# A third batch's pages loaded by GpSimd, a value slab and half a weight matrix loaded by quarters inside the compression

### What is the reference?

```python
kc = compress_rows(kc_rows, pe_k, w1_k, w2_k)          # hidden = gelu(rows @ w1), then @ w2
vc = compress_rows(vc_rows, pe_v, w1_v, w2_v)
o_cmp, p_cmp = compressed_attention(q_raw, qpos, kc, vc)
idx, valid = select_blocks(p_cmp, qpos, n_sel)
o_sel = selected_attention(q_rot, qpos, kb, vb, idx, valid)   # blocks out of pages of the pool
o_a = dilated_attention_sample(qa, ka_buf, va_buf)            # 1024 cached rows of each batch
o = jnp.concatenate([o_a, gate_branches(gl, o_cmp, o_sel, o_win)], axis=-1)
x = layer_norm(DN_ALPHA * x + o @ w_o, ln1_g, ln1_b)
```

### What does the change do?

The third batch's pages (batch 2) were issued by ScalarE, two in each of four steps from step 26 on; now GpSimd issues all eight, ahead of its 24 gate loads, and counts them on a semaphore of their own. The second value slab was one transfer behind the last unit's products; now it goes in four quarters, each once TensorE has read the weights that lie there. The second half of the output weights was the last load of the attention's queue; now its quarters go behind those of the value slab. The remaining lines move semaphores between lists and adapt the counts that are waited for.

```diff
-def load_sel_pages(eng, t, d, s, b, places=range(PAGES)):
+def load_sel_pages(eng, t, d, s, b, done=None):
-    for p in places:
+    for p in range(PAGES):
         r = eng.value_load(t.ptab[0:1, b * PAGES + p:b * PAGES + p + 1], min_val=0, max_val=79)
         eng.dma_start(t.pages[b % 3][:, p].rearrange("p a n -> p (a n)"),
-                      d.sel_pool[bass.ds(r, 1)].rearrange("a p n -> p (a n)")).then_inc(s[f"ld_pg{b % 3}"], 16)
+                      d.sel_pool[bass.ds(r, 1)].rearrange("a p n -> p (a n)")).then_inc(s[done or f"ld_pg{b % 3}"], 16)
...
             load_sel_pages(sp, t, d, s, 1)
-            sp.wait_ge(s["cmp_hid"], 2 * NUC)
-            sp.dma_start(t.va[:, 1].rearrange("p j n -> p (j n)"), d.a_v[1]).then_inc(s["ld_v1"], 16)
+            wo = t.big[:].rearrange("p (k n) -> p k n", k=KD)
+            for j in range(4):
+                rows_used(sp, NUC - 1, j)
+                sp.dma_start(t.va[:, 1, 2 * j:2 * j + 2].rearrange("p j n -> p (j n)"), d.a_v[1][:, 1024 * j:1024 * (j + 1)]).then_inc(s["ld_v1"], 16)
+                sp.dma_start(wo[:, 4 + j], d.w_o[:, 4 + j]).then_inc(s["ld_wo1"], 16)
...
+            gp.wait_ge(s["p_scores"], NU)
+            load_sel_pages(gp, t, d, s, 2, "ld_third")
             gp.wait_ge(s["out0"], 16 * 7)
...
                     prompt(u, j)
-                    if 4 * u + j >= CHOICE and 4 * u + j < CHOICE + 4:
-                        if 4 * u + j == CHOICE:
-                            act.wait_ge(s["p_scores"], NU)
-                        load_sel_pages(act, t, d, s, 2, range(2 * (4 * u + j - CHOICE), 2 * (4 * u + j - CHOICE) + 2))
...
-                    x = b - NB
-                    if x == 0:
-                        sp.wait_ge(s["s_scores"], chunk(b - 2, 3) + 1)
-                    for k in range(4 * x, 4 * x + 4, 2):
-                        sp.dma_start(wo[:, k:k + 2], d.w_o[:, k:k + 2]).then_inc(s[f"ld_wo{x}"], 16)
+                    sp.wait_ge(s["s_scores"], chunk(b - 2, 3) + 1)
+                    for k in range(0, 4, 2):
+                        sp.dma_start(wo[:, k:k + 2], d.w_o[:, k:k + 2]).then_inc(s["ld_wo0"], 16)
...
                 vals(b)
-            keys(NB + 1)
```

More of the change, by code:

```diff
@@ L1118, in sel_scores @@
             def sel_scores(b):
-                pe.wait_ge(s[f"ld_pg{b % 3}"], 16 * PAGES * (b // 3 + 1))
+                if b == 2:
+                    pe.wait_ge(s["ld_third"], 16 * PAGES)
+                else:
+                    pe.wait_ge(s[f"ld_pg{b % 3}"], 16 * PAGES * (b // 3 + (b % 3 < 2)))
                 o = [chunk_begin(b, 4 + x) for x in range(2)]
@@ L1150, in values @@
                 pe.wait_ge(s["s_turned_out"], 4 * b + 4)
-                pe.wait_ge(s[f"ld_v{q}"], 64 * (b // 2 + 1))
+                pe.wait_ge(s[f"ld_v{q}"], 64 * (b // 2 + 1) + 48 * q)
                 if b >= 2:
@@ L1186, in first_outputs @@
                 wo = t.big[:].rearrange("p (k n) -> p k n", k=KD)
-                pe.wait_ge(s[f"ld_wo{part}"], 32)
+                pe.wait_ge(s[f"ld_wo{part}"], 32 if part == 0 else 64)
                 for h in range(2):
@@ L2289 @@
 turned turned_out turned_act rope_c cmp_pg0 cmp_pg1 cmp_bias cmp_turn cmp_hid cmp_gelu cmp_second cmp_done""".split()
-SEMS = """s_turned ptab ca gs ld_ka0 ld_ka1 ld_pg0 ld_pg1 ld_pg2 ld_v0 ld_v1 kept diag p_scores p_masked p_max p_cmax p_csum p_exp p_rec p_fac
+SEMS = """s_turned ptab ca gs ld_ka0 ld_ka1 ld_pg0 ld_pg1 ld_pg2 ld_third ld_v0 ld_v1 kept diag p_scores p_masked p_max p_cmax p_csum p_exp p_rec p_fac
 p_turned p_turned_out p_pv diag_zero p_q p_weighed p_OT s_scores s_read s_max s_exp s_rec s_fac s_turned_out s_pv
@@ L2293 @@
 ld_wq3 ln_sum ln_st ln_mean ln_var ln_root ln_fac ln_scaled ln_lg
-ln_l ln_rg ln_r top topr topb top2 ixf be ber beb bei pr128 pair pair_v bf g_sub g_exp g_den g_fin id_eq id_mul id_sum
+ln_l ln_rg ln_r bei pr128 pair pair_v bf g_sub g_exp g_den g_fin id_eq id_mul id_sum
 id_turn id_out split y_done ld_u0 ld_u1 ld_v20 ld_v21 ld_ln2 y_low u_hi u_lo v_hi v_lo h_mm gelu hw hw_hi hw_lo y_mm c_mm
 W_out onehot zero iota_in st_y""".split()
-LATE_SEMS = """o_mm x_turn x_out x_hi x_lo q_mm q_out sc_mm sc_out x1_twice ld_g0 ld_g1 ld_g2 ld_g3 dots dots_kept n_gelu values st_w0 st_w1 ld_w0 ld_w1
+LATE_SEMS = """top topr topb top2 ixf be ber beb o_mm x_turn x_out x_hi x_lo q_mm q_out sc_mm sc_out x1_twice ld_g0 ld_g1 ld_g2 ld_g3 dots dots_kept n_gelu values st_w0 st_w1 ld_w0 ld_w1
 ld_p0 ld_p1 ld_p2 ld_p3 ld_e0 ld_e1 hp_mm hp_out st_h0 st_h1 ld_h0 ld_h1 gelu_p""".split()
```

### What did one profiled run look like?

One profiled execution on the slowest core, in us unless ns is written; L12 is line 12 of the kernel. 1 busy time (PEld: TensorE's weight loads), 2 busy tenths in 40 slices (PEclk: granted clock), 3 DMA queues, 4 the chain that ended last, 5 costly groups with the idle time before them and its releaser, 6 DMA issues.

```text
span 1310.3 us, 25938 instructions
## 1 busy us (share of the span) xinstructions
PE 1264.3 (96%) x8436; PEld 1075.5 (82%) x8436; DVE 974.5 (74%) x2220; ACT 575.5 (44%) x1067; POOL 307.4 (23%) x521
## 2 busy tenths in 40 slices
PE   9999999889899999999999999999999999999996
PEld 6889888855556678799988988988988988998985
DVE  3666566266604799999988788788788888888886
ACT  4644666254411211143345445445445445545553
POOL 0003230400004588501112122112122222222201
PEclk9999999999999999999999999999999999999998
DMA  8655764579959697759859999999998998998962
GB/s 288 225 163 168 249 224 175 178 279 401 402 211 361 243 334 261 245 192 282 246 177 328 317 321 310 310 323 308 308 327 301 326 318 304 322 318 303 318 193 93
DMA packets 164384, 358.80 MB, mean 274 GB/s; under 512 B 49234, under 2 KB 99090, under 8 KB 160594
## 3 DMA queue, kind: packets, MB, share of 16 engines
q1 hardware_dynamic: 133410, 241.46, 54.5%
q0 software_dynamic: 25424, 111.37, 24.1%
q10 hardware_dynamic: 5472, 4.98, 1.2%
HBM read 341.56 MB, written 53.35 MB: 301 GB/s over the span
## 4 chain that ended last, share of the span: by engine, by line
PE 50%; DVE 4%; issue 2%; DVEq 1%; ACT 1%; POOLq 0%; POOL 0%; ACTq 0%
PE psum L1932 26%; PE psum L1921 7%; PE psum L1920 7%; PE psum L1919 7%; PE psum L1437 2%; PE psum L1945 2%; DVE gated_i L2080 2%; DVE v_lo L2093 0%; DVEq L2080 0%; ACT v_hi L2001 0%; DVE OT L2076 0%; DVE ln_bn L1364 0%; DVE x L1358 0%; DVE gated_lo L2129 0%; DVE x L1387 0%
## 5 line engine op out<-in xcount | busy, mean ns | idle before, releaser
L1921 PE MATMUL psum<-x_hi,u_lo 128*128 128x256 f32 x760 | 215.1, 283 | 0.0
L1920 PE MATMUL psum<-x_lo,u_hi 128*128 128x256 f32 x760 | 215.0, 283 | 0.0
L1919 PE MATMUL psum<-x_hi,u_hi 128*128 128x256 f32 x760 | 214.6, 282 | 0.0
L2093 DVE TENSOR_TENSOR v_lo<-big,v_hi 128x1024 fp32r<-128x1024 f32 x128 | 156.8, 1225 | 35.1 <-ACT v_hi L2001 34.6
L2001 ACT ACTIVATE v_hi<-big 128x1024 fp32r<-128x1024 f32 x128 | 135.4, 1057 | 83.4 <-PE psum L1932 81.2
L1932 PE MATMUL psum<-v_hi,gated_hi 128*128 128x512 f32 x512 | 159.9, 393 | 1.0 <-DVE gated_lo L2129 1.0
L1932 PE MATMUL psum<-v_lo,gated_hi 128*128 128x512 f32 x512 | 158.7, 390 | 0.0
L1932 PE MATMUL psum<-v_hi,gated_lo 128*128 128x512 f32 x512 | 158.3, 390 | 0.0
L1919 PEld LDWEIGHTS psum<-x_hi,u_hi 128*128 128x128 f32 x760 | 145.5, 191 | 3.7
L1920 PEld LDWEIGHTS psum<-x_lo,u_hi 128*128 128x128 f32 x760 | 145.5, 191 | 3.7
L1921 PEld LDWEIGHTS psum<-x_hi,u_lo 128*128 128x128 f32 x760 | 145.5, 191 | 0.0
(11 more groups left out here) (325 smaller groups left out, 2508.7 us busy)
## 6 DMA issues: line engine op xcount, KB each, us to landing
big<-in_peer_v SPq DMA_DIRECT2D x128, 512.0 KB
big<-in_peer_u SPq DMA_DIRECT2D x115, 512.0 KB, 5.0
w_then_a_vals<-in_a_v SPq DMA_DIRECT2D x8, 2048.0 KB
keep_ak<-in_a_k POOLq DMA_DIRECT2D x32, 508.0 KB, 6.5
keep_av<-in_a_v POOLq DMA_DIRECT2D x24, 512.0 KB, 6.3
big<-in_a_k SPq DMA_DIRECT2D x4, 2048.0 KB, 10.3
a_keys<-in_a_k SPq DMA_DIRECT2D x4, 2048.0 KB, 12.4
wq_ring<-in_peer_wq SPq DMA_DIRECT2D x16, 512.0 KB, 6.5
```

The lines of the kernel that those rows point to most:

```text
L1919: pe.matmul(H[:, 0:SEQ], uh[:, q, kc], x1h[:, k, :], start=(k == 0), stop=False)
L1920: pe.matmul(H[:, 0:SEQ], uh[:, q, kc], x1l[:, k, :], start=False, stop=False)
L1921: mm = pe.matmul(H[:, 0:SEQ], ul[:, q, kc], x1h[:, k, :], start=False, stop=(k == KD - 1))
L2093: ve.tensor_tensor(vl[:, q], vs[:, q], vh[:, q].bitcast(F32), ALU.subtract).then_inc(s["v_lo"], 1)
```

### What were the times without the change?

| what | before |
|---|---|
| time of the runs, median | 1314.94 us |
| the profiled execution's own time | 1312.16 us |
| its span in the trace | 1310.3 us |
| mean granted TensorE clock | 0.995 |
| PE busy (share of the span) | 1264.3 us (96%) |
| ScalarE, GpSimd busy | 575.5, 307.4 us |
| issue of the second value slab (2 MB), line 545 | 263.14 us |
| issue of the output weights, first and second half (2 MB each), line 1059 | 347.13 and 350.38 us |
| first product of the attention block | 265.53 us |
| first product of the block after it | 385.39 us |

### What happened to the run time?

Slower: a run takes 0.51% more time than it did.

| | before | after |
|---|---|---|
| time, median | 1314.56 us (5 runs) | 1320.89 us (5 runs) |
| ratio | | 1.0051, 95% interval 1.0040 to 1.0063 |
| span of the profiled execution | 1310.3 us | 1320.3 us |
| last product of the compression starts (first of 16) | 263.67 us | 260.80 us |
| blocks change (compression to attention) | 265.4 us | 273.7 us |

The kernel became slower by 0.5%.

The account below looks back on a forecast made before the run. TensorE was taken to set the pace in the compression's last two units, with GpSimd probably ending last. 1.8, plus 0.6 of 1.5, less about 0.5 for GpSimd, gave 2.2 us saved: 1312.7 us, range 1310.3 to 1314.9.

Parts of the forecast that it names:

- the one on GpSimd: End of the compression: eight page loads at 0.75 to 1.1 us end GpSimd at 262.3 to 265.1, costing about 0.5 us.
- The clock: Behind the stop between the compression's last two units: a shorter stop keeps full clock, saving 1.5 us, at six in ten.
- 1.8 us of the stop: Boundary of the compression's last two units: pages off ScalarE remove its 1.8 us stand before its copy, shortening TensorE's stop.
- The other side: Slowdown case at the compression's end: a page costs GpSimd 1.6 us, blocks change at about 269, 1318.4 us; slower 0.06.
- Loading the second value slab and the second half of the output weights early: Attention: 2 MB each leave the stretch, but DMA has a gap there and TensorE is busy, so nothing is counted.

### Why was the prediction wrong?

**The main cause.** Two things end the compression's block on each engine: its last work and a drain, which has a row of its own in the trace. The next block opened only when GpSimd too had issued its loads and drained. With eight page loads ahead of its 24 gate loads it was done at 273.5 us, where every other engine was done at 262.4; before, it had been done at 261.2 and ScalarE last at 265.2. Moving the pages to GpSimd alone, with nothing else changed, took the time from 1314.4 to 1322.5 us (ratio 1.0063); moving the value slab and the weights alone left it at 1313.5 us (0.9993, interval 0.9984 to 1.0002); and the whole change with the 24 gate loads moved one unit earlier, into GpSimd's idle time, took 1308.9 us (0.9962).

**The step that failed** was the one on GpSimd. The prediction put eight page loads into the 9.25 us in which GpSimd had stood idle before the next block: "GpSimd ends at 262.3 to 265.1", so it "keeps about 1 us of the gain", and the sum took off only 0.5 us for it. Measured, GpSimd was done at 273.5 us and its list moved the change of blocks 8.3 us later. The step had two faults, the first by far the larger.

- The drain was left out. Before the change GpSimd's last issue ended at 256.24 us and the next block's first memset began at 265.49; the prediction took these 9.25 us as idle time that new work could fill. But 5.0 us of them were GpSimd's drain at the block's end (254.1 plus 7.1, done at 261.2). The true slack was from there to the end of the last other engine's drain, 265.2 less 261.2, or 4.0 us. A row for the drain existed under the block's own line; the prediction's rows are of busy time, where a drain does not appear. The drain after the change was longer still, 7.2 us past the last issue.
- The page loads were sized a little low. The prediction took 0.75 to 1.1 us each, 6 to 9 us, from a pair of ScalarE's issues that took 1.49 us. Measured on GpSimd they were 1.15 us each, and the gate loads ended 10.1 us later (266.34 against 256.24): 8.6 us for the eight pages, 0.9 because the first page's issue began 1.7 us after TensorE had released it where the first gate load had begun after 0.8, and 0.6 because this whole execution ran late. With the pages alone on GpSimd, in an execution without that offset, the gate loads ended 9.5 us later (265.71).

The account with measured terms: 10.1 us later, and a drain 2.2 us longer (7.2 us past the last issue against 5.0), make 12.3 us; 4.0 us of slack taken off leave 8.3, by which the blocks changed later (7.7 without the 0.6 us by which the execution ran late). The Trainium skill, "Perfetto Trace Analysis", section "DMA Instruction — SWDGE (GPSIMD)", says that the end shown for a GpSimd load is that of writing descriptors and not of moving data; the trace agrees, since the gate loads' issues took 0.56 us each and landed 2.3 us (before) or 5.2 us (after, DMA busier) behind their issue, in the median. The Trainium skill, "DMA: Bandwidth & Descriptors", section "Latency and other measured facts", puts the floor of a `tensor_load` at about 600 ns. Here the eight `TENSOR_LOAD` records on GpSimd took 0.29 us in the median and 0.50 us at most, so the measurement differs and decides.

**The clock, which the prediction knew only as a gain.** It saw that TensorE's stop of 4.21 us between the compression's last two units was followed by half clock, and hoped to save 1.8 us of the stop and 1.5 us of the half clock. Both came true: the stop was 2.28 us, 1.9 less, the clock stayed at 1.00 behind it, and the last unit's products took 1.5 us less. But it did not apply the same rows to a late change of blocks. TensorE then stood 11.9 us, the granted clock was 0.50 from 265 to 277 us, and the first 16 key products took 3.64 us for 1.92. In the profiled execution the attention was 1.7 us longer, and these 16 products alone are that. With the pages alone on GpSimd it was 3.2 us longer, some of it with a second stretch at lower clock (0.83 in 360 to 370 us). Such stretches also came where no long stop stood at the change of blocks, so the second one isn't shown to follow from the first.

**The other side was named.** "A page costs GpSimd 1.6 us, the blocks change at about 269" had the right mechanism at too high a price per page and with too little behind it; it gave 1318.4 us (measured 1320.89), and the chance of a slowdown was put at 0.06. The blocks changed at 273.7 with a page at 1.15 us, for the drain was missing there as well.

**What held.** Loading the second value slab and the second half of the output weights early was counted as nothing, and alone it moved the time by less than can be told (0.9993, interval 0.9984 to 1.0002). In the trace of the kernel before, the slab's transfer is followed by a stretch where DMA is 0.55 busy, and the weights' second half was last in its queue. With GpSimd's gate loads moved one unit earlier, the time from SyncE's first loads of pages in the attention to the end of the attention was 102.9 us (278.3 to 381.2), against 103.1 before (282.2 to 385.3).

### What carries over to other kernels?

An engine's idle time ahead of a block's end is not all free: look for its drain under the block's own line and take that off first. On GpSimd it ran 5 to 7 us past the last load here, while the other engines' at the same place took 1.1 us or less. When work moves to an engine that seems idle, list all that the engine must still do before the next point where all engines meet, and price each item from a row of that same engine. And when a stop grows, add what the clock takes behind it; moving a list of small loads into an earlier idle stretch cost nothing here and turned a loss of 0.5% into a gain of 0.4%.

### What did the runs show of the hardware that was not expected?

- The end of GpSimd's drain comes 5.0 us (before, and with the quarters alone), 6.3 us (pages alone, and gate loads earlier) or 7.2 us (the change) after the end of its last load's issue. Its length is thus no constant. It was longer where pages had been issued and longest in the one trace where DMA was full as well; with one or two traces of each, what sets it is open. At a later block's end of the kernel before it ended 4.0 us after a plain GpSimd operation, with no load just ahead of it. At the end of the attention, where GpSimd had only run memsets, its drain took 0.05 us. At the compression's end it lasted longer than the landings: the last gate load had landed by 259.4 us before and by 271.8 after (end of the issue plus the longest landing time, 3.2 and 5.5 us), and GpSimd's drain ended at 261.2 and 273.5. What fills the rest is not shown.
- SyncE's drain does not wait for its transfers, and a change of blocks lets them run on. Its drain took 0.12 to 0.13 us each time. In the kernel before it issued the 2 MB slab at 263.14, the blocks changed at 265.4, and DMA was 0.80 busy in 265 to 267 us and 0.99 in 267 to 269.
- Gate loads of 0.2 KB landed later where DMA was busier, but did not wait for the 4 MB to end. Their landing times in the changed kernel, against a median of 2.3 us before:

```profile
DMA to landing us min/median/max: 2.3/5.2/5.5
```

One issued at 261 us had landed by about 267 at the latest, when DMA was still full (1.06 in 267 to 269 us); it ran empty only between 269 and 271 us.
